# Two places for rotary tiles and a further stage; value products of four heads in three banks

## What was changed

Rotary tiles get two places for the normed tile (`normed`, `o_norm`), for the swapped one (`turned`, `inv_den`) and for the cosine product (`probs` 1 and 2). The cosine product moves to `post3` and waits for the normed tile instead of the DMA; sine and sum (`post4`) move from the middle to the end of the next tile, the split (`post5`) to the middle of the one after. The v tiles and memory tiles run with `lag=2`, and every other one of their transposes and head sums goes to bank `A1`. The memory transposes move later in their group. Value products of four heads go to banks by `OUT_BANK`, and up to two division steps are dealt out per step. The start of the kernel is reordered.

```diff
+OUT_BANK = {DIL: (0, 1, 2, 0), MM: (0, 1, 2, 0), FOX: (1, 2, 0, 1)}
...
-            if later:
+            for _ in range(min(2, len(later))):
                 yield later.pop(0)
...
             if h == 0:
-                for r in waiting[4]:
-                    add("post4", r)
-                waiting[5] += waiting[4]
-                waiting[4] = []
+                for r in waiting[5]:
+                    add("post5", r)
+                waiting[5] = []
...
                 for r in waiting[3]:
                     add("post3", r)
-                for r in waiting[5]:
-                    add("post5", r)
-                waiting[5] = []
-                waiting[4] += [r for r in waiting[3] if r.rope]
+                for r in waiting[4]:
+                    add("post4", r)
+                waiting[5] = waiting[4]
+                waiting[4] = [r for r in waiting[3] if r.rope]
                 waiting[3] = []
...
     dense([new("v", DIL, i) for i in range(6)] + pair_of("z", DIL),
-          [("mem_square",), ("mem_scale",)] + [("mem_t", c) for c in range(4)])
-    dense(pair_of("mk", MM) + pair_of("mv", MM))
+          [("room",)] * 5 + [("mem_square",), ("mem_scale",)] + [("mem_t", c) for c in range(4)], lag=2)
+    dense(pair_of("mk", MM) + pair_of("mv", MM), lag=2)
...
-        turned_of = [turned[:, :], probs[:, P_SLOTS - 1, :]]
+        normed_of = [normed[:, :], o_norm[:, :]]
+        turned_of = [turned[:, :], inv_den[:, :]]
...
+        def cosine_place(t):
+            return probs[:, 1 + rope_place(t), :]
...
-                out_users[h % 2].append(((b, h), o_ready, (b, h)))
+                out_users[OUT_BANK[b][h]].append(((b, h), o_ready, (b, h)))
...
+        def turn_place(t):
+
+            return A1 if t.n in in_other_bank else T
...
-                        ob = (O, A0)[h % 2]
+                        ob = (O, A0, A1)[OUT_BANK[b][h]]
...
             first_square(0)
+            first_square(1)
             first_split(0)
-            first_square(1)
             act.wait_ge(params_in, 16 * DEPTH)
             first_high(0)
-            first_square(2)
             first_split(1)
             first_high(1)
+            first_square(2)
+            first_split(2)
             first_square(3)
-            first_split(2)
...
+            x_place(0)
+            x_place(1)
+            dve.wait_ge(x_placed, 4)
+            dve.wait_ge(params_in, 16 * DEPTH)
+            first_low(0, 0)
+            first_low(0, 1)
+            x_place(2)
+            x_place(3)
+            dve.wait_ge(x_placed, 8)
+            for kt in range(KT):
+                if kt >= 2:
+                    first_low(0, kt)
+                first_low(1, kt)
...
-                        dve.tensor_tensor(swapped, normed[:, :], swapped, ALU.add).then_inc(rope_done.sem, 1)
+                        dve.tensor_tensor(swapped, cosine_place(t), swapped, ALU.add).then_inc(rope_done.sem, 1)
...
-                    elif kind == "post4":
-                        t = s[1]
-                        pool.wait_ge(*halves_there(t))
-                        pool.tensor_tensor(normed[:, :], normed[:, :], rope[:, 0, :], ALU.mult).then_inc(cos_done.sem, 1)
+                    elif kind == "post3" and s[1].rope:
+                        t = s[1]
+                        pool.wait_ge(*normed_ready.of(t.n))
+                        pool.tensor_tensor(cosine_place(t), normed_place(t), rope[:, 0, :], ALU.mult).then_inc(cos_done.sem, 1)
```

More of the change, by code:

```diff
@@ L396, in build @@
         first_h_hi = sem("first_h_hi")
-        first_h_lo = sem("first_h_lo")
+        first_h_lo = [sem("first_h_lo0"), sem("first_h_lo1")]
         x_turned = sem("x_turned")
@@ L522, in build @@
         raw_ring = Ring(2, [(t.n, *raw_through(t)) for t in tiles if t.raw])
-        mem_ring = Ring(P_SLOTS - 1, [(c, mem_lo_ready, c) for c in range(4)])
+        mem_ring = Ring(P_SLOTS, [(c, mem_lo_ready, c) for c in range(4)])
         sig_ring = Ring(2, [(t.n, z_ready, t.n) if t.kind == "z" else (t.n, y_gated, tile_at["y", t.branch, t.idx])
@@ L527, in build @@
                                for t in tiles if t.normed or t.kind == "f"])
-        normed_users, turned_users, spare_users = [], [], []
+        normed_users, turned_users = [[], []], [[], []]
         for s in steps:
             if s[0] == "post2" and s[1].normed:
-                normed_users.append((s[1].n, rope_done if s[1].branch == DIL else qk_lo_ready, s[1].n))
+                i = rope_tiles.index(s[1].n) % 2 if s[1].rope else 0
+                normed_users[i].append((s[1].n, rope_done if s[1].rope else qk_lo_ready, s[1].n))
                 if s[1].rope:
-                    (turned_users, spare_users)[rope_tiles.index(s[1].n) % 2].append((s[1].n, qk_lo_ready, s[1].n))
+                    turned_users[i].append((s[1].n, qk_lo_ready, s[1].n))
             elif s[0] == "post2" and s[1].kind == "f":
-                normed_users.append((s[1].n, f_sum, "scan"))
-                turned_users.append((s[1].n, f_turned, 0))
+                normed_users[0].append((s[1].n, f_sum, "scan"))
+                turned_users[0].append((s[1].n, f_turned, 0))
             elif s == ("max", DIL):
-                turned_users.append(("max", max_ready, DIL))
+                turned_users[0].append(("max", max_ready, DIL))
             elif s[0] == "x_sum":
-                turned_users.append(("x_sum", x_total, 0))
-        normed_ring, turned_ring, spare_ring = Ring(1, normed_users), Ring(1, turned_users), Ring(1, spare_users)
+                turned_users[0].append(("x_sum", x_total, 0))
+        normed_ring, turned_ring = [Ring(1, u) for u in normed_users], [Ring(1, u) for u in turned_users]
         gated_ring = Ring(2, [(n, y_added, n) for n in y_added.n] + [(tile_at["y", FOX, KT - 1], last_m, "sum")])
@@ L544, in build @@
         out_users = [[], [], []]
+        in_other_bank = set([t.n for t in tiles if t.n in head_summed.n or t.n in v_turned.n
+                             if t.branch == DIL or t.kind in ("mk", "mv")][1::2])
         for s in steps:
@@ L548, in build @@
             elif s[0] == "post2" and s[1].normed:
-                turn_users.append((s[1].n, rstd_ln, s[1].n))
+                (out_users[2] if s[1].n in in_other_bank else turn_users).append((s[1].n, rstd_ln, s[1].n))
             elif s[0] == "post2" and s[1].n in v_turned.n:
-                turn_users.append((s[1].n, v_ready, s[1].n))
+                (out_users[2] if s[1].n in in_other_bank else turn_users).append((s[1].n, v_ready, s[1].n))
             elif s[0] == "post3" and s[1].kind == "f":
@@ L602, in global_item, with turn_place_free, rope_place, normed_place @@
             return Signal.now * n_items + n
+        def turn_place(t):
+            return A1 if t.n in in_other_bank else T
+        def turn_place_free(t):
+            return (out_ring[2] if t.n in in_other_bank else turn_ring).before(t.n)
+        def rope_place(t):
+            return rope_tiles.index(t.n) % 2 if t.rope else 0
+        def normed_place(t):
+            return normed_of[rope_place(t)]
+        def cosine_place(t):
+            return probs[:, 1 + rope_place(t), :]
         def turned_place(t):
-            return turned_of[rope_tiles.index(t.n) % 2] if t.rope else turned[:, :]
+            return turned_of[rope_place(t)]
         def halves_there(t):
@@ L680, in _ @@
                         t = s[1]
-                        i = rope_tiles.index(t.n) % 2
+                        i = rope_place(t)
                         sp.wait_ge(*normed_ready.of(t.n))
-                        wait(sp, (turned_ring, spare_ring)[i].before(t.n))
+                        wait(sp, turned_ring[i].before(t.n))
                         for q in range(4):
-                            sp.dma_start(turned_of[i][32 * q:32 * q + 32, :], normed[32 * (q ^ 1):32 * (q ^ 1) + 32, :])\
+                            sp.dma_start(turned_of[i][32 * q:32 * q + 32, :], normed_of[i][32 * (q ^ 1):32 * (q ^ 1) + 32, :])\
                                 .then_inc(halves_in[i], 16)
@@ L783, in operand @@
                     else:
-                        once((first_h_lo, KT + kt + 1))
+                        once((first_h_lo[0], kt + 1))
+                        once((first_h_lo[1], kt + 1))
                     return h_hi[:, kt, :], h_lo[:, kt, :]
@@ L849, in _ @@
                         once((const_in, 16 * CONST_LOADS))
-                        wait(pe, turn_ring.before(t.n))
+                        wait(pe, turn_place_free(t))
                         pe.wait_ge(*squared.of(t.n))
-                        mm(T[:, 0:t.width], headsum[:, :], square[:, square_ring.slot(t.n), 0:t.width], start=True, stop=True)\
+                        mm(turn_place(t)[:, 0:t.width], headsum[:, :], square[:, square_ring.slot(t.n), 0:t.width], start=True, stop=True)\
                             .then_inc(head_summed.sem, 1)
@@ L862, in _ @@
```

(35 more changed lines are left out.)

## What the kernel has to compute

```python
h = rms_norm(x, ln_g)
u = h @ w_in                       # q, k, v, z of four branches, forget logits, gate logits
o_sb = stick_breaking_attention(q_sb, k_sb, v_sb)
o_fx = forgetting_attention(rms_norm(q_fx), rms_norm(k_fx), v_fx, log_f)
o_dl = dilated_mixture(rope(rms_norm(q_dl)), rope(rms_norm(k_dl)), v_dl)   # 12 heads, 3 patterns
o_mm = memory_cross_attention(rms_norm(q_mm), rms_norm(km), vm)            # km, vm from mem
merged = sum(sigmoid(gate_b) * ((o_b * silu(z_b)) @ w_br_b) for b in branches)
x = x + merged @ w_out
```

## Baseline

| | |
|---|---|
| median of 3 runs | 1451.46 us (1451.34 to 1453.76) |
| the profiled execution | 1452.88 us, span 1451.1 us |
| TensorE matmul busy | 1352.4 us, 93% of the span |
| VectorE / ScalarE / GpSimd busy | 485.3 / 664.3 / 687.0 us |
| mean granted TensorE clock | 0.971 |
| the chain that ended last | PE 74%, DVE 9%, ACT 7%, POOL 5% |

### One profiled run, no edit

The page is one execution under the profiler, slowest core; times in us unless marked ns, Lnnn a source line. Parts: engine busy times, 40 slices in busy tenths (PEclk is TensorE's granted clock), DMA queues, the critical chain, the costliest instruction groups (busy, mean ns, idle before and its releaser), DMA issues.

```text
span 1451.1 us, 17623 instructions
## 1 busy us (share of the span) xinstructions
PE 1352.4 (93%) x6234; PEld 1048.6 (72%) x6234; DVE 485.3 (33%) x765; ACT 664.3 (46%) x1233; POOL 687.0 (47%) x571
## 2 busy tenths in 40 slices
PE   7987999998899999999998789999889999999998
PEld 5655878765667688888876578778656677888876
DVE  3456240234422122223335553213433312222231
ACT  5334422367444454544444434225664445454441
POOL 3445631244323267767545566213432423776762
PEclk9998999999999999999999999999999999999999
DMA  7443331121222134434354334112122221444442
GB/s 214 122 102 94 88 73 37 37 51 44 52 50 59 44 96 109 115 100 117 98 156 120 95 88 109 30 31 51 44 51 52 52 64 50 108 113 105 106 116 87
DMA packets 210031, 120.78 MB, mean 83 GB/s; under 512 B 9752, under 2 KB 200472, under 8 KB 209944
## 3 DMA queue, kind: packets, MB, share of 16 engines
q1 hardware_dynamic: 209944, 119.66, 31.7%
HBM read 107.04 MB, written 6.29 MB: 78 GB/s over the span
## 4 chain that ended last, share of the span: by engine, by line
PE 74%; DVE 9%; ACT 7%; POOL 5%; issue 4%; DMA 1%; SPq 0%; DVEq 0%; ACTq 0%; POOLq 0%
PE dense L728 56%; PE score L728 9%; PE acc L728 3%; PE out L728 3%; POOL normed L1646 2%; POOL w_lo L1601 2%; ACT w_hi L1145 1%; DVE turned L1467 1%; DVE normed L1456 1%; PE turn L728 1%; DVE negmax L1509 1%; DVE raw L1409 1%; DVE probs L1467 1%; PE turn L863 1%; ACT dq_hi L1221 1%
## 5 line engine op out<-in xcount | busy, mean ns | idle before, releaser
L1601 POOL TENSOR_TENSOR w_lo<-w_raw,w_hi 128x512 fp32r<-128x512 f32 (+1 forms) x404 | 489.0, 1216 | 671.9 <-ACT w_hi L1145 627.1
L728 PE MATMUL dense<-h_hi,w_hi 128*128 128x512 f32 x1168 | 511.2, 438 | 25.5 <-DVE raw L1409 20.7
L728 PE MATMUL dense<-h_lo,w_hi 128*128 128x512 f32 x1168 | 467.2, 400 | 0.0
L728 PE MATMUL dense<-h_hi,w_lo 128*128 128x512 f32 x1168 | 466.7, 400 | 0.0
L728 PEld LDWEIGHTS dense<-h_hi,w_hi 128*128 128x128 f32 x1168 | 226.3, 194 | 98.8 <-DVE raw L1409 26.8
L728 PEld LDWEIGHTS dense<-h_lo,w_hi 128*128 128x128 f32 x1168 | 226.6, 194 | 54.3 <-issue 14.2
L1145 ACT ACTIVATE w_hi<-w_raw 128x512 fp32r<-128x512 f32 (+1 forms) x401 | 232.7, 584 | 66.4 <-PE dense L728 64.1
L728 PEld LDWEIGHTS dense<-h_hi,w_lo 128*128 128x128 f32 x1168 | 225.6, 193 | 50.6
L1407 DVE TENSOR_TENSOR sig<-dense,x_rstd_row 128x512 f32<-128x512 f32 x48 | 33.2, 692 | 212.0 <-issue 122.7
L1409 DVE TENSOR_TENSOR raw<-dense,x_rstd_row 128x512 f32<-128x512 f32 x80 | 55.1, 688 | 136.4 <-PE dense L728 107.9
L1198 ACT ACTIVATE sig<-sig 128x512 f32<-128x512 f32 x48 | 30.3, 632 | 125.9 <-DVE sig L1407 125.9
(11 more groups left out here) (252 smaller groups left out, 1901.4 us busy)
## 6 DMA issues: line engine op xcount, KB each, us to landing
w_raw<-in_w_in SPq DMA_DIRECT2D x292, 256.0 KB, 2.9
w_raw<-in_w_out SPq DMA_DIRECT2D x32, 256.0 KB, 2.8
x_scratch<-v_dil SPq DMA_DIRECT2D x16, 256.0 KB, 3.5
w_raw<-in_w_mem_kv SPq DMA_DIRECT2D x16, 256.0 KB, 2.8
v_dil<-x_scratch SPq DMA_DIRECT2D x16, 256.0 KB, 2.8
turned<-normed SPq DMA_DIRECT2D x48, 64.0 KB, 2.0
probs<-normed SPq DMA_DIRECT2D x48, 64.0 KB, 2.0
silu_z<-in_mem SPq DMA_DIRECT2D x4, 512.0 KB
```

The source lines that it names most:

```text
L728: return nc.tensor.matmul(o, lhsT, rhs, start=start, stop=stop, skip_group_check=True)
L1601: pool.tensor_tensor(w_lo[:, g % SPLIT_SLOTS, c], w_raw[:, g % RAW_SLOTS, c], f(w_hi[:, g % SPLIT_SLOTS, c]), ALU.subtract).then_inc(w_lo_ ...
```

## Measured

New time over old: 0.9566, so faster.

The kernel after the change takes 1389.61 us (median of four, 1386.69 to 1391.83) against 1452.39 us before on the same chips: 62.8 us less, ratio 0.9566 with a 95% interval of 0.9545 to 0.9587. The profiled execution took 1388.89 us, its span is 1387.1 us. TensorE is busy for 1329.0 us, 96% of the span, and the mean granted clock rose from 0.971 to 0.985. Taken as time lost to the lower of the clock's two levels, that is 0.029 x 1451.1 = 42 us before and 0.015 x 1387.1 = 21 us after. Both are estimates from above, because TensorE is idle in part of the stretches at the lower level.

What follows compares the result with a forecast made beforehand. The prediction took TensorE's waits for VectorE's raw copies, late behind a serial loop in the rotary tiles, as the limit there. Sum: 1451.5 - 40 - 11 - 2 + 2, about 1400 us, between 1377 and 1426 us in 8 cases of 10.

Steps and rivals of the forecast that it cites:

- What bounds the stretch: Rotary q and k tiles of the dilated branch: TensorE waits for VectorE's raw copies, 20.7 us in all.
- The loop around one place: Rotary tiles: swap, cosine, sum and next normalization run serially over one `normed` place; two places and extra stage undo it.
- The pace left over: Rotary tiles after the change: GpSimd and VectorE together need 6.6 us, TensorE 6.0; 6.8 us a tile taken.
- The forecast's rival: Rotary tiles: GpSimd and VectorE block each other, tile stays 8.5 us; part of the 1456 us case, slower's chance 0.03.
- the rotary term: Twelve rotary tiles in each of two layers: 1.7 us saved a tile, about 40 us.
- Banks and divisions: Value products: third bank and earlier divisions remove most of 14.2 us of waits for `o_norm`, say 11 us.
- The start: Start of the kernel: its reordering should give about 2 us.
- later memory transposes: Memory transposes moved later in their group: may cost 1 us a layer, 2 us in the sum.
- The forecast's counter-case: Rotary tiles stay 8.5 us, late memory tiles stall key projection 3 us a layer: near 1456 us; slower's chance 0.03.

## Looking back

### Why the prediction came out near, and where it was wrong

The forecast was 1400 us, within 1377 to 1426; the median is 1389.61 us. The main cause of the 62.8 us is the rotary part: the second places, the cosine ahead of the swap's landing, and the sum a stage later. With it alone put back, and everything else kept, the kernel took 1432.07 us, 42.5 us more. What the rotary part did was to cut a loop of waits through the engines' in-order queues; a typical rotary tile went from about 8.3 to 6.15 us, which is TensorE's own pace. Part of the gain came as clock: the granted clock in the rotary stretch went from 0.91 to 1.00 as the idle gaps there closed. In a window of 94 us of that stretch before, TensorE was idle for 94.0 - 78.95 = 15 us, and the lower level cost some 0.09 x 94 = 8.5 us, an estimate.

- **What bounds the stretch.** The forecast read from the matmul rate (0.326 against 0.229 us each) that TensorE is not the limit there, and that VectorE's late raw copies hold it. That held: the copies' wait is gone after the change and came back with 30.3 us when the rotary part was put back.
- **The loop around one place: wrong in its place.** The forecast saw a loop over one place for the normed tile, through the swap, the cosine and the sum, which two places and the extra stage take apart. With one normed place again, freed as soon as swap and cosine are done, and all else as after the change, the kernel took 1392.03 us, which cannot be told from 1389.61, and TensorE was busy for all of the 92 us of a rotary stretch. In the old order the sum, which frees the place, stands ahead of the next norm in VectorE's own queue, so a second place alone could not let that norm go earlier. What pays is the order. With the sum back ahead of the next norm the kernel took 1400.89 us, 11.3 us more; with the cosine moved a stage later, beside the sum, 1414.50 us, 24.9 us more. The latter loop ran through GpSimd, VectorE and ScalarE: sum behind cosine, split behind sum, next weights behind split, next cosine behind next weights, 7.40 us around.
- **A chain that the forecast left out.** In the kernel before, the cosine was held in two ways at once: by the swap's landing, and by the low part of the weights, which hangs on the raw copy through ScalarE. In a tile of layer 2 the sine started on the landing at 814.36 us, and the cosine at 814.40 us, right behind a low part that ended at 814.39. By these rows, shortening the swap alone would hardly have helped, though no run did that; the early cosine leaves both. It was the larger of the two cuts whichever way it is taken: with the sum in its old stage, early cosine and second places together bring 1432.07 down to 1400.89 us, 31.2 us, and the later sum then 11.3; the other way round the later sum and the places bring 17.6 us and the early cosine then 24.9, from a cosine that stood a stage later still. The forecast had not weighed it by itself.
- **The pace left over: mis-sized.** The forecast took GpSimd and VectorE together as the next limit, 3 x 1.28 + 4 x 0.69 = 6.6 us, and 6.8 us a tile. That they shut each other out held: in a rotary tile of the kernel after, the ends of their operations alternate at 0.55 and 1.14 or 1.15 us. The Trainium skill, "SBUF — State Buffer", section "Who interferes with whom", says that a VectorE instruction with two SBUF inputs contends with a GpSimd instruction that reads SBUF, while one with at most one SBUF input, outside the two-port modes, does not; the trace agrees, with a sum of 1.66 us and a raw copy out of PSUM of 0.69 us beside GpSimd's work. But the ends stand closer together than the durations of the same operations alone, so by these spacings one engine holds the other for less than a row's duration. By them and the norm's 0.75 us the sum is 3 x 1.15 + 3 x 0.55 + 0.75 = 5.85 us, under TensorE's 6.15, so TensorE set the pace. The gain is some 2.2 us a tile, not 1.7. The forecast's rival, that blocking keeps a tile at 8.5 us, did not come about.
- **The size of the rotary term: too small.** 40 us were forecast; 42.5 us is what putting it back costs. In the trace the rotary stretches themselves are 57 us shorter. With the rotary part put back they are 55 us longer than after the change, and the v and z tiles right behind them 9 us shorter, which takes up most of the difference: the stall that the last rotary tile causes there is made up within a tile or two.
- **Banks and divisions: too small.** 11 us were forecast from 14.2 us of waits for the division. The attention stretches became 22 us shorter. The third bank by itself is worth 4.9 us (1394.51 us with two). In the last part of these stretches, 7.1 us shorter in each layer, two banks with the divisions dealt out two at a time already give 4.6 us and the third bank 2.5, over both layers 9.2 and 5.0 us. The clock there rose from 0.96 to 1.00, with two banks as well. The other 8 us were not taken apart; in the part where they lie, kernels with the same banks and divisions differ among themselves by some 3 us a layer.
- **The start.** 2 us were forecast, the copies of the first tiles stand 1.3 us earlier.
- **The give-back: missed.** The forecast charged 2 us to later memory transposes. The v, z and memory tiles in fact gave back about 17 us by the trace, and the transposes were not the reason. With a lag of two tiles the product of a z tile, which frees its place among the two raw ones, comes in the list behind the copy of the memory key tile that needs the place, and with the shorter memory tiles the copies waited 20.7 us for it. With the z and memory tiles back at a lag of one, and the transposes still late, the kernel took 1377.25 us, 12.4 us less than the change as made. The forecast's counter-case had a stall of the late memory tiles, but not this cause.

That the total lies near is in part luck: by the trace the rotary stretches gave 57 us instead of 40 and the attention stretches 22 instead of 11, and the tiles between them took back 17 instead of 2.

### What to carry to other kernels

When engines walk one list in order, look for loops across their queues, and ask of each operation what stands behind it, not only what it waits for: a second buffer may be worth next to nothing where the order of a queue already makes its user wait, here 2.4 us of 62.8. Before cutting one chain, look for another that ends at the same time, as the low part of the weights did here beside the swap. A product that does not need a transfer should be dealt out ahead of it, one stage before its use. A longer lag for one kind of tile delays the freeing of every place that those tiles hold; check the next tiles in the list for who wants it.

### What the runs showed of the hardware

Where GpSimd and VectorE shut each other out, an operation ends sooner after the other engine's than it takes alone. Alone, a GpSimd subtraction took 1.28 us and a VectorE sum 0.69 us. In turns with the other engine, in one tile of the kernel after, GpSimd's operations ended 1.14 or 1.15 us behind VectorE's and VectorE's 0.55 us behind GpSimd's. Adding up such durations overstates the joint limit, here 6.6 against 5.85 us a tile.
